# ALiBi's reference in the middle of a query group, and longer exponential groups in three heads

### Which function is being tuned?

```python
h = rms_norm(x, norm_g[l]); proj = h @ w_in[l]      # q, k, v, z_a, u, vb, z_b, g_a, g_b
def one_block(args):
    ...
    s = jnp.einsum('bqhmd,bkhmd->bhmqk', qi, k) * scale
    s = s - slopes[None, :, None, None, None] * dist_i.astype(jnp.float32)
    s = jnp.where(causal, s, NEG_INF)
    p = jax.nn.softmax(s, axis=-1)
    a = p[:, :, 0] - lam * p[:, :, 1]
    return jnp.einsum('bhqk,bkhe->bqhe', a, v)
o = rms_norm(o, subln_g[l]) * (1.0 - lam_init); y_a = o * silu(z_a)
y_b = spatial_gating(gelu(u), gelu(vb), ...) * silu(z_b)
merged = sigmoid(g_a) * (y_a @ w_a) + sigmoid(g_b) * (y_b @ w_b)
x = x + merged @ w_out; y = rms_norm(x, final_g)
```

### What was edited?

Heads 0, 1, 2, 3 had pieces of 64, 128, 128 and 256 columns; they get 128, 128, 256 and 512. The bias of a piece no longer places the reference at the last query of the piece, but at its middle (`SPAN/2`), for all heads. The special table columns for pieces of 64 are gone. Since `quanta_of` calls `segments`, the distribution of the projections over the steps of heads 2 and 3 changes too.

```diff
-GRAIN = [64, 128, 128, 256, 512, 512, 512, 512]
+GRAIN = [128, 128, 256, 512, 512, 512, 512, 512]
 NDJ = 16
+
+SPAN = {128: 127, 256: 383, 512: 895}
...
-def bias_column(h, kind, dj, half=0):
-    if half:
-        return 3 * NDJ * NH + 4 * kind + dj
+def bias_column(h, kind, dj):
     return (h * 3 + kind) * NDJ + dj
-NBIAS = 3 * NDJ * NH + 12
+NBIAS = 3 * NDJ * NH
...
     for a, b in zip(cuts, cuts[1:]):
-        half = 1 if b % 128 else 0
-        block = 4 * G + (b - 1) // 128
-        if g > 128:
-            block = 4 * G + -(-b // g) * g // 128 - 1
+        block = 4 * G + -(-b // g) * g // 128 - 1
         kind = 2 if which and i_d >= 0 and a < c0 + 128 else which
-        out.append((a, b, bias_column(h, kind, block - j, half)))
+        out.append((a, b, bias_column(h, kind, block - j)))
...
-                    bias[:, bias_column(h, kind, dj)] = NEG if gone else np.minimum(0.0, slopes[h] * (ki - 127.0 - d))
-                    if h == 0 and dj < 4:
-                        bias[:, bias_column(h, kind, dj, 1)] = NEG if gone else np.minimum(
-                            0.0, slopes[h] * (ki - 63.0 - d))
+                    ahead = np.minimum(0.0, ki - 127.0 - d) + SPAN[GRAIN[h]] / 2
+                    bias[:, bias_column(h, kind, dj)] = NEG if gone else slopes[h] * ahead
```

### What did one profiled run look like?

One profiled execution on the slowest core, in us unless ns is written; L12 is line 12 of the kernel. 1 busy time (PEld: TensorE's weight loads), 2 busy tenths in 40 slices (PEclk: granted clock), 3 DMA queues, 4 the chain that ended last, 5 costly groups with the idle time before them and its releaser, 6 DMA issues.

```text
span 1347.1 us, 27386 instructions; the slowest of 8 cores (1341.0 to 1347.1 us)
## 1 busy us (share of the span) xinstructions
PE 1223.0 (91%) x9768; PEld 683.3 (51%) x9886; DVE 564.3 (42%) x1041; ACT 733.7 (54%) x1285; POOL 131.3 (10%) x184
## 2 busy tenths in 40 slices
PE   1687999999999999899888978999999999999997
PEld 1454566566566556456464543444555444444443
DVE  3583223323323421433435456940347522233367
ACT  4575777777777777778665576333333211111143
POOL 0001001002001001101011141001000001101000
PEclk9898999999999999999999976999999999999999
DMA  9843000003000000300000072223326204174024
GB/s 212 253 143 48 2 2 2 2 2 48 2 1 2 1 1 8 43 1 2 1 2 1 1 92 35 32 32 44 50 68 124 48 0 63 45 144 63 1 79 172
DMA packets 64194, 63.06 MB, mean 47 GB/s; under 512 B 2880, under 2 KB 53440, under 8 KB 64064
## 3 DMA queue, kind: packets, MB, share of 16 engines
q0 software_dynamic: 49920, 25.17, 14.8%
q1 hardware_dynamic: 14144, 36.13, 8.3%
HBM read 78.07 MB, written 8.39 MB: 64 GB/s over the span
## 4 chain that ended last, share of the span: by engine, by line
PE 79%; ACT 8%; issue 5%; DMA 4%; DVE 3%; POOL 1%; ACTq 0%; DVEq 0%; POOLq 0%
PE psall L624 29%; PE psall L558 12%; PE psall L519 11%; PE psall L525 9%; PE psall L542 8%; ACT sb_P L756 7%; PE psall L635 4%; PE psall L686 4%; DMA sb_wV<-w_in 4%; POOL sb_P L475 1%; DVE sb_KT L861 1%; PE psall L651 1%; PE psall L661 1%; PE psall L491 1%; DVE sb_fo L871 0%
## 5 line engine op out<-in xcount | busy, mean ns | idle before, releaser
L756 ACT ACTIVATE sb_P<-psall,sb_bias 128x256 bf16<-128x256 f32 (+4 forms) x850 | 520.1, 662 | 196.7 <-PE psall L542 192.8
L558 PE MATMUL psall<-sb_V,sb_P 128*128 128x130 bf16 x3192 | 279.2, 223 | 50.3 <-ACT sb_P L756 30.9
L624 PE MATMUL psall<-sb_hT_own,sb_wh 128*128 128x512 bf16 x1252 | 292.3, 379 | 1.5
L558 PEld LDWEIGHTS psall<-sb_V,sb_P 128*128 128x128 bf16 x3192 | 207.3, 98 | 133.1 <-issue 94.8
L624 PEld LDWEIGHTS psall<-sb_hT_own,sb_wh 128*128 128x128 bf16 x1280 | 123.3, 98 | 139.9
L542 PE MATMUL psall<-sb_QT,sb_KT 64*128 64x512 bf16 (+3 forms) x1060 | 181.8, 341 | 2.8 <-issue 1.3
L783 ACT ACTIVATE sb_tA<-psall 128x512 bf16<-128x512 f32 x96 | 57.3, 597 | 219.4 <-PE psall L624 219.3
L475 POOL TENSOR_TENSOR sb_P<-sb_P,sb_trim 128x256 bf16<-128x256 bf16 x128 | 88.0, 688 | 617.6 <-ACT sb_P L756 617.6
L864 DVE CAST sb_V<-psall 128x512 bf16<-128x512 f32 x58 | 40.1, 692 | 163.0 <-PE psall L525 163.0
L542 PEld LDWEIGHTS psall<-sb_QT,sb_KT 64*128 64x128 bf16 x1060 | 50.8, 93 | 88.3 <-issue 46.9
L861 DVE CAST sb_KT<-psall 128x512 bf16<-128x512 f32 x62 | 42.8, 690 | 113.1 <-PE psall L519 96.6
(11 more groups left out here) (119 smaller groups left out, 1009.6 us busy)
## 6 DMA issues: line engine op xcount, KB each, us to landing
sb_xt<-x SPq DMA_DIRECT2D x32, 512.0 KB, 14.9
sb_wh<-w_in POOLq DMA_DIRECT2D x24, 512.0 KB, 11.4
sb_o_n<-x SPq DMA_DIRECT2D x8, 512.0 KB, 10.3
sb_YA<-x SPq DMA_DIRECT2D x8, 512.0 KB, 11.0
out<-sb_o_n SPq DMA_DIRECT2D x16, 256.0 KB, 2.1
out<-sb_YA SPq DMA_DIRECT2D x16, 256.0 KB, 2.2
sb_wK<-w_in POOLq DMA_DIRECT2D x4, 512.0 KB, 6.9
sb_wQ<-w_in POOLq DMA_DIRECT2D x4, 512.0 KB, 9.5
```

Of the source, the lines that this page charges most:

```text
L558: mm = e.matmul(reg, lhsT=P[n % NP][:, m, i * 128:(i + 1) * 128], rhs=V[p % 2][:, NOWN * which + j, :], start=first, stop=False, skip_grou ...
L624: mm = e.matmul(bank(b), lhsT=wt[:, dc, c4 * 128:(c4 + 1) * 128], rhs=srcT[:, dc, tg * 512:(tg + 1) * 512], start=(dc == 0), stop=(dc == 7))
L756: ex = e.activation(out=P[n % NP][:, :, a:b], in_=S[:, :, a:b], func=AF.Exp, scale=0.125, bias=bias[:, col:col + 1])
```

### What were the times without the change?

| | before |
|---|---|
| median of 3 runs | 1347.58 us (1346.91 to 1348.31) |
| the profiled execution's own time | 1348.22 us |
| its span on the slowest core | 1347.1 us |
| spans of the 8 cores | 1341.0 to 1347.1 us |
| TensorE (PE) busy | 1223.0 us, 91% |
| ScalarE (ACT) busy | 733.7 us, 54% |
| exponentials (line 756) | 850, 520.1 us busy, from 112.1 to 824.3 us |

### Did it help?

Run time went down by 0.54%.

| | before | after |
|---|---|---|
| median, later executions included | 1348.2 us | 1342.9 us |
| ratio, 95% interval | | 0.9946 (0.9934 to 0.9958) |
| exponentials | 850, 520.1 us busy | 696, 498.9 us busy |
| ScalarE busy | 733.7 us | 712.5 us |
| spans of the 8 cores in the profiled execution | 1341.0 to 1347.1 us | 1332.6 to 1339.1 us |

The change won 0.54%, about 7.3 us (1348.2 x 0.0054; 5.7 to 8.9 by the interval).

What follows compares the result with a forecast made beforehand. TensorE was taken to set the pace in heads 3 and 2, and to become head 0's limit at half clock, with latencies. Terms 3.2 + 3.5 + 4 = 10.7 us gave 1337 us, range 1331 to 1343.5.

Steps and rivals of the forecast that it cites:

- ScalarE's saving: Heads 0, 2 and 3: 154 fewer of 850 exponential instructions, ScalarE sheds some 24 us, most of it not on the path.
- Head 3: TensorE's 5.3 us of waits for an exponential shrink by some 60%, through shorter exponential chains and newly spread projections: 3.2 us.
- Head 2: TensorE's 5.8 us of waits for an exponential shrink by some 60%, for the same reasons as in head 3: 3.5 us.
- Head 0: No projections; TensorE at half clock becomes the limit; 1 to 1.3 us from each of four groups, fewer from the first: 4 us.
- That TensorE becomes the limit: Head 0's steady part: ScalarE falls to about 6.3 of 10 us busy, TensorE stays at 7.9 or so and limits.
- The gates start earlier and cost what they did: Behind head 0: gates start earlier by what head 0 gains, at unchanged cost, since their weights have landed.
- The way to end slower: Heads 3 and 2: clumped projections idle TensorE, its clock falls earlier, about 1352 us; slower was given 0.02.

### Why was the prediction right in direction and too high in size?

The main cause of the outcome: joining pieces saves ScalarE 21.5 us of busy time, and the kernel gets back only what TensorE had waited for exponentials. Waits of 4.9, 6.2 and 3.8 us in heads 3, 2 and 0 became 2.5, 2.6 and 1.2, and the three stages became 1.5, 3.8 and 2.5 us shorter (95.5 to 94.0, 82.7 to 78.9, 42.0 to 39.5 us). In head 0 the gain was capped by GpSimd's triangle product and the weight loads issued among these products. No other stage of attention moved but head 1, by 0.9 us, and that is short falls of TensorE's clock on more cores before than after. The ratio was 0.9946 (0.9934 to 0.9958). The prediction had 10.7 us, a ratio of 0.992: more than the interval allows (5.7 to 8.9 us), though 1342.9 us lies inside its range of 1331 to 1343.5.

- **ScalarE's saving.** Forecast: some 24 us by 0.148 us for each pair of short pieces joined; measured: 21.5 us in the three heads. In head 0 it was 9.1 us for 62 joins (34.56 to 25.43), 0.147 each, as forecast. In the other two the prices were off: head 2 joins 256 elements to 512, for which the forecast's own working gives 0.178 us, but its sum took 0.15, and 6.6 us for 48 joins is 0.138; head 3 joins 512 to 1024, was priced at 0.178 from shorter ones, and 5.8 us for 44 is 0.131. So the wrong price in head 2 made the sum better than its working, by luck. Little hung on it, as this saving is no term of the 10.7 us. The Trainium skill, "ScalarE: Activation LUTs", section "What ACT_TABLE_LOAD costs", gives an activation with a bias pointer 280 ns + 0.833 ns per element, and an overlap of 93 ns between neighbours. The traces agree within 4%: 376, 476 and 684 ns for 128, 256 and 512 elements, against 387, 493 and 706. An estimate from that page's figures makes a join between neighbours worth 280 - 93 = 187 ns; the runs showed 131 to 147.
- **Head 3: forecast 3.2 us, measured 1.5. This term was mis-sized.** The forecast was that 60% of TensorE's waits for exponentials go, and nothing comes in their place. They fell by 2.4 of 4.9 us, 49%, and 0.9 us of other waits came. The step that failed was that the new spread of the projections takes waits away without making others. With the new spread alone head 3 took 95.8 us, 0.3 more than before; with the joined pieces alone 94.1 us. The spread shortened the waits for exponentials, but waits for VectorE's copies of the output sums went from 0.6 to 1.5 us.
- **Head 2: forecast 3.5 us, measured 3.8.** The waits for exponentials fell by 3.6 of 6.2 us, near the forecast 60%. The joined pieces alone gave 2.6 us and the spread alone 1.3, so here both halves work, and add.
- **Head 0: forecast 4 us, measured 2.5. This is the other mis-sized term.** The forecast took TensorE at half clock as the next limit, at 1 to 1.3 us for each full group. Measured were 0.1, 0.6, 1.0 and 0.75 us in the four groups. The missing part was GpSimd: with its triangle product left out of both kernels, joining the pieces was worth 5.4 us (40.3 to 34.9) and not 2.5. With the clock falling equally early in both it was still 4.7. The product's waits had been seen, 5.5 us, but only the first group was marked down for them, and the second, where TensorE still waits for the first group's last product, gained too little as well. They are worst where GpSimd also issues weight loads: with these issued behind head 0, the first group of the changed kernel fell from 9.44 to 7.89 us and the second from 10.40 to 9.55. That TensorE becomes the limit held better further on: in the third group, where no load is issued, it was busy 8.42 of 10 us at half clock, and the gain of 1.0 us was as forecast.
- **The gates start earlier and cost what they did.** 521.8 and 521.9 us: right.
- **The way to end slower**, clumps of projections and an earlier fall of the clock: only a little of it happened. TensorE's waits for VectorE's copies of the output sums grew from 0.6 to 1.5 us in head 3, and those for its copies of Q and K from 1.5 to 2.3 us in head 2. But with the new spread alone head 2 got 1.3 us shorter and head 3 only 0.3 longer, and in head 0 the half clock began 3.6 to 6.0 us after the head's start before the change and 3.6 to 5.2 us after it.

What stays open: how much of head 0 is the half clock itself, as no run kept it at full. Some of the 5.4 us is clock, which fell later on five cores of the changed kernel without the product; the 4.7 us above are what is left without that. And the loads were moved behind head 0 in the changed kernel alone, so how the cap divides between the product and the loads in front of it isn't shown.

### What carries over to other kernels?

A cheaper instruction on an engine that isn't the pacing one is worth the pacing engine's waits for it, and no more. Add those up by stage, and before counting them look at who is the next to end the same wait: here it was GpSimd in head 0 and VectorE's copies in head 3.

A schedule that is computed from a cost estimate changes when the work changes; try the two halves apart, since one can give 1.3 us in one stage and take 0.3 in another.

An issue of a load takes the engine that issues it: 0.9 us each on GpSimd here, in front of products that TensorE waits for. By the Trainium skill, "DMA: Bandwidth & Descriptors", section "SWDGE vs HWDGE vs iDMA", a transfer that casts must be issued from GpSimd, as these float32 to bfloat16 loads are; no run here tried another engine.

### What did the runs show of the hardware?

The granted clock fell from 1.00 to 0.50, the lower of its two levels, for 3.4 us at a time in stages that are 90% filled on the whole, on some cores and not on others. In the changed kernel head 2 took 78.9 us on the five cores without such a dip and 80.0 on the three with one; head 1 took 69.3 and 70.7 in the same way. That is all of the scatter of these stages, and the 0.9 us by which head 1's median differs between the two kernels: five cores had a dip in it before, three after. A dip on core 0 of the changed kernel, and the 3.4 us behind it:

```profile
639.30:642.70 3.40, 3.40 (x17) 1.43 (x16) 1.39 (x5) 1.58 (x3) 0.00 (x0) 0.50 0.00 0
642.70:646.10 3.40, 3.18 (x23) 1.56 (x23) 1.75 (x3) 1.92 (x5) 0.00 (x0) 1.00 0.00 0
```

In the dip TensorE is busy all the time and gets 17 matmuls of the same kinds done instead of 23: one of the K projection takes 565 ns on average instead of 388, one of P x V 312 instead of 221. What came just ahead of it, in the window and in TensorE's waits:

```profile
635.90:639.30 3.40, 1.56 (x12) 0.85 (x14) 1.93 (x5) 0.95 (x2) 0.56 (x1) 1.00 0.00 0
...
PE psall L516 <- DVE sb_KT L858: 1.9, 1, 1.9
```

TensorE was busy less than half of that time, since it waited 1.9 us for VectorE's copy of K (`sb_KT`). In the changed kernel each of the six dips of heads 2 and 1 stands by such a wait, of 1.7 to 1.9 us: it begins in the wait's last 0.3 us or up to 1.6 us behind it. The cores without a dip have the same wait at the same place, so the wait alone doesn't decide; what does isn't shown.

In head 0 the clock stayed at half although TensorE, at that clock, was busy 84% of the time (8.42 of 10 us): 37.5 to 41 us on all cores of both kernels, until 2.0 to 5.5 us into the gates. The Trainium skill, "TensorE: Matmul & The Clock Gate", section "Part 1: The HAM clock gate (the "warmup" mystery)", says that the clock follows how busy TensorE has been recently; the fall early in head 0 fits that, as the projections that fill TensorE end there: in the changed kernel it was busy 62.21 of 69.30 us in head 1 and 5.63 of the first 10 us of head 0. The dips behind a wait fit it too.
